# First mixer of a two-layer streaming encoder: the output gates' projection moved from the head into the tiles

## The chip, the cores and the metric

The kernel runs on one core of one Trainium2 chip, in float32 throughout. The metric is the device time of one execution in microseconds. A TensorE matmul is called PE below, VectorE is DVE, ScalarE is ACT, GpSimd is POOL and SyncE is SP; PEld is TensorE's weight load.

## The reference, cut to what matters

The program is one inference step of a trunk with two layers (an mLSTM and retention mixer, then a gated DeltaNet mixer), each followed by a mixture of 32 experts. There are 288 tokens: two prompt tiles of 128 and one sample tile of 32. The change lies in the first mixer:

```python
qa, ka, va, oa, ia, fa, qb, kb, vb, gb = split_cols(h @ w_in, AB_SPLITS)
...
ya, c1, n1, m1 = mlstm_scan(qa, ka, va, ig, lf, c0, n0, m0)
ya = rmsnorm(ya, norm_a) * jax.nn.sigmoid(to_heads(oa, H_A))
qb, kb = rotary(qb, pos), rotary(kb, pos) * DK_B ** -0.5
yb, s1 = retention_scan(qb, kb, vb, s0)
yb = rmsnorm(yb, norm_b) * jax.nn.silu(to_heads(gb, H_B))
y = jnp.concatenate([ya, yb], axis=-1) @ w_out
```

`h` is 288 x 1024 and `w_in` is 1024 x 4104. The projection `h @ w_in` is made in eight pieces of 512 columns: 0 is qa, 1 is ka, 2 is va, 3 is oa (the output gates), 4 is qb, 5 is kb, 6 is vb, 7 is gb.

## The kernel before, in words

**Pieces of weights.** SP loads piece p of `w_in` (2 MB) into slot p mod 4 of the tile `W`. From piece 4 on it waits until the piece that holds the slot has been used: piece 6 needs the use of piece 2, piece 7 that of piece 3, the two halves of `w_out` (pieces 8 and 9) that of pieces 4 and 5, and the first three expert matrices of layer 0 that of pieces 6 and 7. A piece counts as used when its group for tile 1 is complete, which is why the tiles come in the order 0, 2, 1.

**Groups.** Pieces 0 and 1 are projected transposed, channel by channel (`project`). Pieces 2 to 7 are projected token by token (`project_gates`): a group (p, t) multiplies the tokens of tile t with piece p, in 8 steps over the 1024 inputs. For the tiles of 128 tokens a step is one matmul with 512 columns out; for the tile of 32 tokens it is four matmuls of 128 columns. A group goes into one of two PSUM banks that take turns (the lane `background`, banks 4 and 5), and ACT copies it out (`take_tokens`, lines 1228 and 1232), with Sigmoid for piece 3, Silu for piece 7 and a plain copy for the others.

**Order.** In `layer_ab` PE first makes the norm's transposes, pieces 0 and 1, and then the groups of pieces 2 and 3 for all tiles (line 598). ACT marks `z_ready` when it has taken the last of them, and the mLSTM loop over the three tiles starts. Each tile is a chain that goes to and fro between PE, DVE and ACT: a broadcast, a row maximum on DVE, the last row (`last_row`), exponentials on ACT, the scores, their transposes, the reads of the state, the update of the state, and the transposes of the result (`finish_half`). At four places of each tile PE does groups of later pieces, so as to have something to do while the others work. The table `BESIDE` lists, for each tile, what stands at these four places: `[0]` after the broadcast, `[1]` after the last row, `[2]` between the scores and their transposes (inside `half`), `[3]` ahead of `finish_half`. `_LOW` and `_HIGH` are the two halves of a group's 8 steps, `_ALL` is all of them. ACT goes through the same table, taking a group at the place where its last step stands.

After the three tiles a second loop does the retention half in the same manner, with the groups of piece 7 and then the output product in its waits, and the experts of layer 0 follow. Every engine runs its instructions strictly in the order in which they are written.

Of the kernel before, what the change touches and what calls it, by code (L numbers as in the profile page):

```python
# [51 lines left out]
for _n, _w in _SAMPLE_SIZES:  # L52
# [6 lines left out]


_LOW, _HIGH, _ALL = range(0, 4), range(4, 8), range(8)
BESIDE = [[[(4, 0, _LOW)], [(4, 0, _HIGH)], [(5, 0, _LOW)], [(5, 0, _HIGH), (6, 0, _ALL), (4, 2, _ALL)]],
          [[(4, 1, _LOW)], [(4, 1, _HIGH)], [], [(5, 2, _ALL), (5, 1, _ALL)]],
          [[(6, 2, _ALL), (6, 1, _LOW)], [], [], [(6, 1, _HIGH)]]]


SCATTERS = 5
# [61 lines left out]
def trunk(nc, a):  # L129

    with ExitStack() as ctx:
# [36 lines left out]
        def heads4(ap):  # L168
            return ap.rearrange("p (h n) -> p h n", n=P)
# [153 lines left out]
        def _(pe):  # L323
# [83 lines left out]
            def project_gates(t, p, steps, bank):  # L407


                if t == 0 and steps[0] == 0:  # L410
                    piece_in[p % 4].wait(pe, 16)
                if steps[0] == 0:
                    bank = background.open(pe)
                n, c = N_TOK[t], ROW[t]
                w = W[:, p % 4, :].rearrange("p (k n) -> p k n", k=KT)
                for k in steps:
                    if t < 2:
                        last = mm(bank[:n, :], HT[:, k, c:c + n], w[:, k, :], k == 0, k == KT - 1)
                    else:
                        for q in range(4):  # L420
                            last = mm(bank[32 * q:32 * q + n, 0:P], HT[:, k, c:c + n], w[:, k, P * q:P * q + P],
                                      k == 0, k == KT - 1)
                if steps[-1] == KT - 1:
                    background.close(last)
                    if t == 1:
                        piece_done.append((background.full.sem, background.full.made))
                return bank
# [93 lines left out]
            def project_tokens(work):  # L521

                for p, t, steps in work:
                    units[0] = project_gates(t, p, steps, units[0])
# [61 lines left out]
            def cumulate(w):  # L586
                E["lf_ready"].wait(pe)
                bank = L0.open(pe)
                L0.close(mm(bank[:, 0:3 * w], tri_incl, lg[:, 0:3 * w]))

            def layer_ab():
                norm(0)
                small_projection(8, 0, 2, beside=range(1))
                for c in range(1, 8):
                    project(c, L1)
                    if c == 4:
                        cumulate(4)
                project_tokens([(p, t, _ALL) for p in (2, 3) for t in (0, 2, 1)])
                const_in.wait(pe, 16)

                E["z_ready"].wait(pe)
                for t in range(TILES):
                    n, c = N_TOK[t], COL[t]
                    beside = BESIDE[t]
                    bank = L1.open(pe)
# [502 lines left out]
        def _(act):  # L1108
# [53 lines left out]
            def to_tokens(t, groups, free=True):  # L1162
                n = N_TOK[t]
                if not free:
                    E["tile_done"].wait(act)
                for g in groups:
                    bank = L1.take(act)
                    do(nc.scalar.copy(TM[:n, 4 * g:4 * g + 4, :], heads4(bank[:n, :])), L1.taken)
                E["tm_act"].mark(act.nop())
# [38 lines left out]
            def scores_T(n):  # L1208
                bank = L1.take(act)
                do(nc.scalar.copy(ST[:n, :, :n], heads4(bank[:n, :])[:, :, :n]), L1.taken)  # L1210
                E["st_ready"].mark(act.nop())

            def layer_ab():
# [5 lines left out]
                def take_tokens(work):  # L1219

                    for p, t, steps in work:
                        if steps[-1] < KT - 1:
                            continue
                        n, first = N_TOK[t], 4 * (p - 2)
                        func = {3: ACT.Sigmoid, 7: ACT.Silu}.get(p, ACT.Copy)
                        bank = background.take(act)
                        if t < 2:
                            do(nc.scalar.activation(tok[t][:n, first:first + 4, :], heads4(bank[:n, :]), func),
                               background.taken)
                        else:  # L1230
                            for q in range(4):
                                do(nc.scalar.activation(tok[t][:n, first + q, :], bank[32 * q:32 * q + n, 0:P], func),
                                   background.taken if q == 3 else None)

                take_tokens([(p, t, _ALL) for p in (2, 3) for t in (0, 2, 1)])
                E["z_ready"].mark(act.nop())

                for t in range(TILES):
                    n = N_TOK[t]
                    to_tokens(t, (1,), free=t == 0)  # L1240
                    take_tokens(BESIDE[t][0])
                    E["ein_ready"].wait(act)
# [5 lines left out]
                    E["p_ready"].mark(act.nop())  # L1248
                    take_tokens(BESIDE[t][1])
                    take_tokens(BESIDE[t][2])  # L1250
                    scores_T(n)
                    y_squares(n, 0, GAM[0])
                    take_tokens(BESIDE[t][3])
                    y_T(t, 0)
# [1295 lines left out]
```

## Time and profile before

| | |
|---|---|
| median of 3 runs | 1515.1 us (1514.55, 1515.1, 1518.49) |
| the profiled execution's own time | 1517.37 us |
| its span | 1515.5 us |
| mean granted clock of PE | 0.969 |
| PE busy | 1319.7 us, 87% |
| DVE, ACT, POOL busy | 476.4, 248.4, 61.5 us |
| DMA | 454.01 MB, mean 300 GB/s |

The span is what the profiler recorded between the first and the last instruction; the execution took 1.87 us more than it. The page shows the span in 40 slices of about 38 us. The first mixer fills a little more than the first six of them:

```profile
PE   8999889999888797887899878989998888798785
PEclk9999799999999999999899889999999999999999
DMA  9733136999999999999543100047999999999996
```

The digits are tenths: PE's busy share, the clock granted to PE and the share of the DMA engines. The fifth slice of the clock (about 152 to 189 us) is the lowest of the whole program.

### The profile page before, as it was taken

How to read it: one execution, taken by the hardware profiler on the slowest of the kernel's cores; microseconds unless marked ns; L12 is line 12 of the kernel's file. 1: busy time of each engine (PE TensorE's matmuls, PEld its weight loads, DVE VectorE, ACT ScalarE, POOL GpSimd, SP SyncE). 2: the span in 40 equal slices, each digit the busy share in tenths (PEclk: the TensorE clock that was granted, in tenths of full speed). 3: DMA queues.
4: the chain of work that ended last, by engine and by line, in shares of the span. 5: the costliest groups of instructions: out<-in, count | busy, mean ns of one | idle time of the engine just before them, and what ended most of it. 6: DMA issues, size and time to landing. Idle time of an engine off the chain costs nothing.

```text
span 1515.5 us, 35632 instructions
## 1 busy us (share of the span) xinstructions
PE 1319.7 (87%) x15774; PEld 855.0 (56%) x15774; DVE 476.4 (31%) x1244; ACT 248.4 (16%) x634; POOL 61.5 (4%) x99
## 2 busy tenths in 40 slices
PE   8999889999888797887899878989998888798785
PEld 6555547556555454454578567556565465455452
DVE  1033455322132122122254546354232222222132
ACT  2122213101010000101222411233011000000011
POOL 2000103000000000001100001010000000000000
PEclk9999799999999999999899889999999999999999
DMA  9733136999999999999543100047999999999996
GB/s 293 152 86 119 63 118 241 378 399 428 428 429 428 429 428 429 429 429 414 129 157 118 58 4 15 4 179 291 397 402 427 429 428 428 429 429 429 428 428 255
DMA packets 53003, 454.01 MB, mean 300 GB/s; under 512 B 5553, under 2 KB 6097, under 8 KB 28353
## 3 DMA queue, kind: packets, MB, share of 16 engines
q1 hardware_dynamic: 51024, 448.35, 73.2%
q0 software_dynamic: 1904, 4.58, 1.1%
q8 instruction: 58, 0.95, 0.3%
q14 instruction: 17, 0.13, 0.0%
HBM read 449.55 MB, written 3.35 MB: 299 GB/s over the span
## 4 chain that ended last, share of the span: by engine, by line
PE 69%; DMA 19%; DVE 7%; issue 3%; ACT 1%; POOL 0%; DVEq 0%; SPq 0%; ACTq 0%; POOLq 0%
PE bank L325 67%; DMA W<-in_moe_w_up 18%; PE bank L328 2%; DVE zT L2145 1%; DVE zT L2140 1%; DMA conv_sb<-in_conv_state 1%; DVE HN L1444 1%; DVE zT L2150 1%; DVE HN L1464 0%; DMA X<-in_x_prompt 0%; DVE TM L1444 0%; DVE gain L1444 0%; DVE W L1444 0%; DVE W L1464 0%; DVE W L1453 0%
## 5 line engine op out<-in xcount | busy, mean ns | idle before, releaser
L325 PE MATMUL bank<-W,zT 128*32 128x128 f32 (+2 forms) x10304 | 660.3, 404 | 86.2 <-DMA W<-in_moe_w_gate 33.1
L325 PEld LDWEIGHTS bank<-W,zT 128*32 128x32 f32 (+1 forms) x10304 | 388.8, 125 | 323.8 <-DMA W<-in_moe_w_gate 43.7
L2140 DVE TENSOR_TENSOR zT<-zT,bank 128x128 f32<-128x128 f32 x64 | 18.4, 287 | 465.3 <-PE bank L325 465.3
L325 PE MATMUL bank<-W,HT 128*32 128x128 f32 (+1 forms) x768 | 135.4, 387 | 4.2 <-issue 2.4
L325 PE MATMUL bank<-HT,W 128*128 128x288 f32 x512 | 128.9, 412 | 3.1 <-ACT zT L1174 3.1
L1417 ACT COPY zT<-bank 32x256 f32<-32x256 f32 x128 | 46.6, 364 | 448.6 <-PE bank L325 447.0
L325 PEld LDWEIGHTS bank<-HT,W 128*128 128x128 f32 x512 | 97.3, 192 | 31.0 <-ACT zT L1174 3.8
L325 PE MATMUL bank<-zT,HN 128*128 128x128 f32 (+1 forms) x832 | 101.4, 281 | 1.1 <-DVE HN L1444 0.7
L325 PEld LDWEIGHTS bank<-zT,HN 128*128 128x128 f32 (+1 forms) x832 | 95.8, 192 | 8.8 <-issue 7.4
L2150 DVE COPY zT<-bank 32x256 f32<-32x256 f32 x128 | 53.3, 417 | 137.2 <-PE bank L325 135.2
L325 PEld LDWEIGHTS bank<-W,HT 128*32 128x32 f32 (+1 forms) x768 | 61.1, 138 | 57.9 <-issue 54.3
L325 PE MATMUL bank<-zT,HT 128*128 128x512 f32 (+1 forms) x256 | 67.9, 496 | 16.6 <-DVE zT L2150 16.6
L325 PEld LDWEIGHTS bank<-zT,HT 128*128 128x128 f32 (+1 forms) x256 | 25.5, 148 | 58.9 <-issue 46.8
L328 PE MATMUL bank<-const,zT 128*128 128x128 f32 (+4 forms) x116 | 28.9, 312 | 32.9 <-DVE zT L2140 28.1
L1411 ACT ACTIVATE zT<-bank 128x128 f32<-128x128 f32 x64 | 17.7, 277 | 221.6 <-PE bank L325 221.6
L328 PEld LDWEIGHTS bank<-const,zT 128*128 128x128 f32 (+4 forms) x116 | 14.9, 143 | 68.7 <-DVE zT L2140 46.5
L2176 DVE TENSOR_TENSOR X<-X,bank 128x512 f32<-128x512 f32 x64 | 44.0, 687 | 28.0 <-PE bank L325 28.0
L1402 ACT ACTIVATE zT<-bank,gcol 128x128 f32<-128x128 f32 x64 | 18.2, 368 | 159.4 <-PE bank L325 159.4
L2359 POOL TENSOR_SCALAR sm<-sm 128x1 f32<-128x1 f32 (+3 forms) x21 | 3.9, 187 | 714.6 <-ACT zT L1114 477.6
L325 PEld LDWEIGHTS bank<-W 32*32 32x32 f32 (+3 forms) x1304 | 19.6, 111 | 20.5 <-DVEq L1459 13.4
L325 PE MATMUL bank<-W 32*32 32x32 f32 (+3 forms) x1304 | 23.3, 200 | 8.7 <-DVEq L1459 4.4
L325 PE MATMUL bank<-const 128*128 128x128 f32 x188 | 30.4, 320 | 0.0
(278 smaller groups left out, 922.9 us busy)
## 6 DMA issues: line engine op xcount, KB each, us to landing
W<-in_moe_w_down SPq DMA_DIRECT2D x64, 2048.0 KB, 23.3
W<-in_moe_w_gate SPq DMA_DIRECT2D x62, 2048.0 KB, 21.4
W<-in_moe_w_up SPq DMA_DIRECT2D x62, 2048.0 KB, 22.7
W<-in_ab_w_in SPq DMA_DIRECT2D x8, 2048.0 KB, 14.4
W<-in_c_w_in SPq DMA_DIRECT2D x8, 2048.0 KB, 17.1
W<-in_ab_w_out SPq DMA_DIRECT2D x2, 2048.0 KB, 7.9
TM<-in_moe_w_gate SPq DMA_DIRECT2D x2, 2048.0 KB, 20.4
zT<-in_moe_w_up SPq DMA_DIRECT2D x2, 2048.0 KB, 19.1
```

Of the source, the lines that this page charges most:

```text
L325: return nc.tensor.matmul(out, lhsT, rhs, start=start, stop=stop)
L328: return nc.tensor.transpose(out, src, ident[:n, :n])
L1402: nc.scalar.activation(xg[:, k, :], banks[1][:, (k - 4) * P:(k - 3) * P], ACT.Copy, scale=gcol[:, 4 + l, k:k + 1]).then_inc(m["xg_act"] if ...
L1411: nc.scalar.activation(sg[u % 2], banks[2 + u % 2][:, 0:P], ACT.Silu).then_inc(m["silu"], 1)
L1417: ins = nc.scalar.copy(ys[BLK * u:BLK * u + BLK, 256 * c:256 * c + 256], banks[5 + u % 2][BLK * c:BLK * c + BLK, 0:256])
L1444: do(v.tensor_tensor(out, i0, i1, op), event)
L2140: v.tensor_tensor(hid[u % 2], sg[u % 2], banks[u % 2][:, 0:P], ALU.mult).then_inc(m["hidden"], 1)
L2145: v.tensor_copy(hidT[u % 2], banks[4][:, 0:P]).then_inc(m["hiddenT"], 1)
L2150: ins = v.tensor_copy(ys[BLK * u:BLK * u + BLK, 256 * c:256 * c + 256], banks[5 + u % 2][BLK * c:BLK * c + BLK, 0:256])
L2176: v.tensor_tensor(x, x, banks[4 + i][:, :], ALU.add).then_inc(m["added"], 1)
L2359: do(nc.gpsimd.tensor_scalar(src, src, scale, EPS, ALU.mult, ALU.add))
```

## The change

Piece 3, the output gates, no longer stands in the head. Its groups take the places that piece 4 had in the tiles, and what stood there moves later: piece 4 by half a tile to a tile, and so on up to piece 6. Place `[2]` of tile 1 and the places `[1]` and `[2]` of tile 2, which were empty, now hold a group or a part of one. The groups and their sizes are the same; the places and the banks differ.

```diff
-BESIDE = [[[(4, 0, _LOW)], [(4, 0, _HIGH)], [(5, 0, _LOW)], [(5, 0, _HIGH), (6, 0, _ALL), (4, 2, _ALL)]],
-          [[(4, 1, _LOW)], [(4, 1, _HIGH)], [], [(5, 2, _ALL), (5, 1, _ALL)]],
-          [[(6, 2, _ALL), (6, 1, _LOW)], [], [], [(6, 1, _HIGH)]]]
+BESIDE = [[[(3, 0, _LOW)], [(3, 0, _HIGH)], [(4, 0, _LOW)], [(4, 0, _HIGH), (5, 0, _ALL), (3, 2, _ALL)]],
+          [[(3, 1, _LOW)], [(3, 1, _HIGH)], [(4, 2, _ALL), (4, 1, _LOW)], [(4, 1, _HIGH), (6, 0, _ALL)]],
+          [[(5, 2, _ALL), (5, 1, _LOW)], [(5, 1, _HIGH)], [(6, 2, _ALL)], [(6, 1, _ALL)]]]
...
-                project_tokens([(p, t, _ALL) for p in (2, 3) for t in (0, 2, 1)])
+                project_tokens([(2, t, _ALL) for t in (0, 2, 1)])
...
-                take_tokens([(p, t, _ALL) for p in (2, 3) for t in (0, 2, 1)])
+                take_tokens([(2, t, _ALL) for t in (0, 2, 1)])
```

On PE, in the head of the mixer. `bank<-W,HT 128x512` is a step of a group of 128 tokens, `32x128` one of the sample's; the transposes `const,zT` open tile 0. Before:

```order
L325 MATMUL bank2<-HT,W 128x288 x8
L325 MATMUL bank3<-HT,W 128x288 x8
L325 MATMUL bank4<-W,HT 128x512 x8
L325 MATMUL bank5<-W,HT 32x128 x32
L325 MATMUL bank4<-W,HT 128x512 x8
L325 MATMUL bank5<-W,HT 128x512 x8
L325 MATMUL bank4<-W,HT 32x128 x32
L325 MATMUL bank5<-W,HT 128x512 x8
L328 MATMUL bank2<-const,zT 128x128 x4
```

Now:

```order
L325 MATMUL bank2<-HT,W 128x288 x8
L325 MATMUL bank3<-HT,W 128x288 x8
L325 MATMUL bank4<-W,HT 128x512 x8
L325 MATMUL bank5<-W,HT 32x128 x32
L325 MATMUL bank4<-W,HT 128x512 x8
L328 MATMUL bank2<-const,zT 128x128 x4
```

Two groups of 8 and one of 32 matmuls, those of piece 3, are gone from between piece 2 and tile 0.

On PE, the third tile from its last row (`sm,const`) to the transposes of its result (`const,W 128x32`). Before:

```order
L325 MATMUL bank0<-sm,const 128x8
L325 MATMUL bank1<-zT 32x32 x4
L328 MATMUL bank3<-const,HN 32x32 x4
L325 MATMUL bank0<-state2,zT 32x128 x4
L325 MATMUL bank1<-sm,zT 32x1 x4
L325 MATMUL bank0<-zT,HN 32x128 x4
L325 MATMUL bank1<-zT,HN 128x128 x4
L325 MATMUL bank0<-const,HN 128x1 x4
L325 MATMUL bank4<-W,HT 128x512 x4
L328 MATMUL bank2<-const,W 128x32 x4
```

Now:

```order
L325 MATMUL bank0<-sm,const 128x8
L325 MATMUL bank4<-W,HT 128x512 x4
L325 MATMUL bank1<-zT 32x32 x4
L325 MATMUL bank5<-W,HT 32x128 x32
L328 MATMUL bank3<-const,HN 32x32 x4
L325 MATMUL bank0<-state2,zT 32x128 x4
L325 MATMUL bank1<-sm,zT 32x1 x4
L325 MATMUL bank0<-zT,HN 32x128 x4
L325 MATMUL bank1<-zT,HN 128x128 x4
L325 MATMUL bank0<-const,HN 128x1 x4
L325 MATMUL bank4<-W,HT 128x512 x8
L328 MATMUL bank2<-const,W 128x32 x4
```

Four wide matmuls now stand between the last row and the scores (`zT 32x32`), 32 small ones between the scores and their transposes (`const,HN 32x32`), and eight instead of four ahead of the last row shown.

On ACT, the third tile from the copy of its keys (L1168) to the squares of its result (L1197). L1228 and L1232 take groups, L1243 to L1246 are the exponentials. Before:

```order
L1168 COPY TM<-bank2 32x512
L1232 ACTIVATE zT<-bank5 32x128 x4
L1243 ACTIVATE sm<-sm 32x12
L1244 ACTIVATE sm<-sm 128x4
L1246 ACTIVATE W<-W,sm 32x32 x4
L1210 COPY HN<-bank3 32x4x32
L1197 ACTIVATE W,sm<-W 32x128 x4
```

Now:

```order
L1168 COPY TM<-bank2 32x512
L1232 ACTIVATE zT<-bank5 32x128 x4
L1243 ACT_TABLE_LOAD
L1243 ACTIVATE sm<-sm 32x12
L1244 ACTIVATE sm<-sm 128x4
L1246 ACTIVATE W<-W,sm 32x32 x4
L1228 ACTIVATE zT<-bank4 128x512
L1232 ACTIVATE zT<-bank5 32x128 x4
L1210 COPY HN<-bank3 32x4x32
L1197 ACTIVATE W,sm<-W 32x128 x4
```

A table load now stands ahead of the exponentials and two takes stand ahead of the copy of the transposed scores (L1210). In the same way tiles 0 and 1 each have the load of the Sigmoid's table and the take of piece 3 behind their exponentials, and tile 1 has a load of the exponential's table ahead of them. The order on DVE, SP and POOL is the same as before.

## Rows read from the trace of the kernel before

**Rows 1.** The page: busy time of the engines, and the chain that ended last, by engine

```profile
PE 1319.7 (87%) x15774; PEld 855.0 (56%) x15774; DVE 476.4 (31%) x1244; ACT 248.4 (16%) x634; POOL 61.5 (4%) x99
PE 69%; DMA 19%; DVE 7%; issue 3%; ACT 1%; POOL 0%; DVEq 0%; SPq 0%; ACTq 0%; POOLq 0%
```

**Rows 2.** PE by stage (tiles 1, 2, retention tile 0): length, busy, clock, DMA

```profile
117.18:142.95 25.77, 24.15 (x165) 1.00 0.28 93
142.95:169.44 26.49, 21.84 (x150) 0.74 0.28 96
169.44:197.03 27.59, 23.05 (x141) 0.94 0.25 89
```

**Rows 3.** SP's issues by time (start, length), and a piece's time to landing

```profile
17.31 20.42 SPq L2242 DMA_DIRECT2D W<-in_ab_w_in  x3
...
68.92 0.37 SPq L2242 DMA_DIRECT2D W<-in_ab_w_in  x1
...
84.94 0.37 SPq L2242 DMA_DIRECT2D W<-in_ab_w_in  x1
...
241.79 0.33 SPq L2285 DMA_DIRECT2D W<-in_moe_w_gate  x1
...
W<-in_ab_w_in SPq DMA_DIRECT2D x8, 2048.0 KB, 14.4
```

**Rows 4.** PE's timeline, tile 1: scores' transposes, and place [3]

```profile
128.05 0.66 PE L328 MATMUL bank<-const,HN 128*128 128x128 f32 x4 [0.94 <-DVEq L1459]
...
134.09 9.02 PE L325 MATMUL bank<-W,HT 128*32 128x128 f32 x80
```

**Rows 5.** PE's timeline, tile 2, from its last row to place [3]

```profile
149.76 0.38 PE L325 MATMUL bank<-sm,const 32*128 32x8 f32 x2
151.50 0.44 PE L325 MATMUL bank<-zT 128*32 128x32 f32 x8 [1.36 <-DVEq L1459]
153.87 0.39 PE L328 MATMUL bank<-const,HN 32*32 32x32 f32 x4 [1.93 <-DVEq L1459]
154.19 1.92 PE L325 MATMUL bank<-state,zT 128*32 128x128 f32 x8
...
157.04 3.88 PE L325 MATMUL bank<-zT,HN 32*32 32x128 f32 x16 [0.56 <-DVE HN L1444]
160.72 1.70 PE L325 MATMUL bank<-const,HN 32*128 32x1 f32 x8
162.35 5.92 PE L325 MATMUL bank<-W,HT 128*128 128x512 f32 x8
```

**Rows 6.** PE's timeline, the same forms at full clock

```profile
122.54 3.68 PE L325 MATMUL bank<-W,HT 128*128 128x512 f32 x8
...
133.11 1.05 PE L325 MATMUL bank<-const,HN 128*128 128x1 f32 x8 [0.52 <-DVE W L1444]
...
231.20 1.06 PE L325 MATMUL bank<-state,W 128*32 128x128 f32 x8
232.19 2.14 PE L325 MATMUL bank<-zT,HN 32*32 32x128 f32 x16
```

**Rows 7.** ACT's timeline: a table load, a sample's take, tile 2's exponentials

```profile
87.10 1.28 ACT L1243 ACT_TABLE_LOAD   x1
...
146.26 1.17 ACT L1232 ACTIVATE zT<-bank 32x128 f32<-32x128 f32 x4 [1.09 <-PE bank L325]
...
151.97 1.38 ACT L1246 ACTIVATE W<-W,sm 32x32 f32<-32x32 f32 x4
```

**Rows 8.** PE in stretches of 1 us: length, busy, granted clock, DMA

```profile
153.00:154.00 1.00, 0.13 (x3) 0.60 0.00 0
...
166.00:167.00 1.00, 1.00 (x3) 0.57 0.07 10
...
181.00:182.00 1.00, 1.00 (x6) 0.50 0.00 0
```

**Rows 9.** All engines, 120 us of layer 0's experts: PE, PEld, DVE, ACT, POOL, clock, DMA

```profile
420.00:540.00 120.00, 99.90 (x1420) 61.67 (x1421) 28.44 (x69) 11.02 (x34) 0.00 (x0) 0.97 1.01 428
```

## The prediction

> **What bounds the kernel now.** I began with the page. PE is busy 87% of the span and holds 69% of the chain that ended last, with DMA at 19% [rows 1]. That is a mean over stages of different kinds, so I went to the stretch of the change, first by stage, then along PE's timeline, and at each gap to the engine that ended it.
>
> In the tiles of the first mixer PE is nearly always at work. Tile 1 takes 25.77 us with 24.15 busy at full clock; tile 2 takes 26.49 us with 21.84 busy, at a mean clock of 0.74 [rows 2], though it has fewer tokens and less filler. The reader is to see three waits on DVE and ACT there: 0.94 us ahead of the transposed scores of tile 1, which has nothing at place [2] [rows 4], and in tile 2 1.36 us ahead of the scores and 1.93 us ahead of their transposes [rows 5]. In the last of these the clock falls: the mean is 0.60 between 153 and 154 us, in which PE was busy 0.13 us, and the level rises from 1.2 back to 2.4 GHz only between 166 and 167 us [rows 8]. What PE does in between is thin work for 32 tokens and then half a group.
>
> So in this mixer PE's own work bounds, plus the few waits that nothing covers, plus a spell at half clock that follows them.
>
> DMA does not bound here: its share is 0.25 to 0.28 in these stages [rows 2]. In the experts behind it DMA does, at 1.01 of the engines and 428 GB/s [rows 9]; there a shift of the start is what counts.
>
> **The change part by part.**
>
> *The head.* Piece 3's three groups leave it. Their time can be read from SP, which issues piece 6 when the last group of piece 2 is done and piece 7 when the last of piece 3 is: 84.94 - 68.92 = 16.02 us [rows 3]. ACT's mark for the start of the tiles follows the take of piece 2's last group as it followed piece 3's, so tile 0 starts 16.0 us sooner.
>
> *The tiles get it back.* Half a wide group (4 matmuls, two records each) is 3.68 us by its row, overlap included, so some 3.6; eight wide and 32 small ones are 9.02 us [rows 4, 6], so the 32 small ones are about 1.8. Tile 0 holds as much as before (20 wide, 32 small). Tile 1 gets 8 wide ones more (7.2 us), tile 2 gets 8 wide and 32 small (9.0 us). 7.2 + 9.0 = 16.2, the same work as what left the head. By itself the move is worth nothing; the gain is what it covers.
>
> *Tile 1, place [2].* It was empty and now holds 1.8 + 3.6 = 5.4 us against a wait of 0.94. That wait goes: **0.94 us**.
>
> *Tile 2, places [1] and [2].* From the end of the last row (149.76 + 0.38 = 150.14) the scores could start after 1.36 us, and place [1] now holds 3.6: **1.36 us**. The transposes could start at 153.87, that is 3.73 us behind the last row. PE will now come to them after 3.6 + 0.44 (scores) + 1.8 = 5.84 us: **1.93 us**, if nothing new is late. What is late next is ACT. It has a table load of 1.28 us more [rows 7] between DVE's scalars and the exponentials. There is no mark between the take ahead of it and that load, so I count it behind the wait for the scalars, with no cover on ACT. Then the transposes could start after 3.73 + 1.28 = 5.01 us, still 0.83 before PE comes. Behind that ACT takes the 32 small ones, 1.17 us [rows 7], before it may copy the transposed scores. PE asks for that copy only after the transposes and the read of the state with DVE's pass on it, about 2.3 us behind place [2] (0.3 and the 2.0 worked out below), which leaves 1.1 us for a copy of 32x128. So both are covered, but with about a microsecond, not with several. Without that cover I would lose at most the load, 1.28.
>
> The Trainium skill, page "ScalarE: Activation LUTs", section "What ACT_TABLE_LOAD costs", puts a switch of tables at about 2.66 us, load and drain. By that the transposes would be ready after 6.39 us and PE would wait 0.55 us; the sum would be 0.55 us less. The trace shows 1.28 us for the load, with the next instruction free to start right behind it.
>
> *The other table loads.* Four switches are added (Sigmoid in tiles 0 and 1, exponential in tiles 1 and 2) and one, in the head, goes. Those of tiles 0 and 1 stand right behind or well ahead of the exponentials, while PE is in places [1] and [2] (3.6 us or more) and waits for nothing of ACT. I take them at nothing; with their cover gone two would cost 2 x 1.28.
>
> *The clock in tile 2.* With the waits of 1.36 and 1.93 us filled by dense matmuls, I expect no fall at 153. The same forms at full clock: the read of the state 1.06 instead of 1.92, the pair of products 2.14 instead of 3.88, the column sums 1.05 (of 128 rows, the nearest there is) instead of 1.70, half a wide group 3.68 instead of 5.92 [rows 5, 6]. That is 0.86 + 1.74 + 0.65 + 2.24 = **5.5 us**. (So the state's read and DVE's pass, 2.85 us at half clock with the wait of 0.56, are about 2.0.) Its bounds: nothing if the clock falls all the same, and 5.5 if it doesn't; above 5.5 nothing is to be had in this stage. I take 5.5, since retention's tile 2 does the same thin work (the last two of [rows 6]) at full clock, with no long wait ahead of it.
>
> *Queues.* SP's order is unchanged, but its waits move. Piece 7 is now issued when (3,1) is done, in place [1] of tile 1. That is about 117.18 - 16.02 + 9 = 110 us, and a piece lands in 14.4 us [rows 2, 3], so by 125; its first use is near 160. The output weights and the first expert matrices wait for pieces 4 to 7 as before and have tens of microseconds to spare. Piece 4 is used in tile 0's place [2], at about 79, which is 8 us sooner than before; it is the last of the three issued between 17.31 and 37.7 [rows 3], over 40 us ahead, and is there. POOL and DVE keep their order.
>
> *Behind the mixer.* The retention loop is unchanged, and its clock is as it falls: 0.94 in its first tile [rows 2], which is 0.06 x 27.59 = 1.7 us to win or to lose. The experts' stream starts with SP's issue at 241.79 [rows 3], which waits for the end of the mixer, so it starts as much sooner and ends as much sooner. Nothing behind it hangs on a fixed time.
>
> **Sum.** 0.94 + 1.36 + 1.93 + 5.5 = 9.7 us. Against the profiled execution (1515.5 of span and 1.87 around it, 1517.37 in all) that gives 1507.6. That execution was 2.3 us above the median of the runs shown, 1515.1, and I assume that the change does not alter this: **1505.4 us**.
>
> **The rivals.**
>
> *A. As worked out:* 1505.4, with 1.7 us up or down for where the clock falls in retention and 1 us for the medians. Own range 1502.5 to 1507.5.
>
> *B. The clock falls all the same.* Tile 2 still has some 6 us of thin work in one piece between places [2] and [3], with a wait or two in it. For it: in retention's first tile PE was at 1.2 GHz between 181 and 182 us [rows 8] though the waits there were under a microsecond each. Against it: tile 1 had a wait of 0.94 us inside its own chain, and kept the clock [rows 2, 4]. Price: between 1.7 (what retention's first tile loses) and 5.5; the time is 1507.1 to 1510.9. The Trainium skill, page "TensorE: Matmul & The Clock Gate", section "Part 4: PE-mode transpose", says that a transpose doesn't count as a busy engine for the clock as a product does. By that the new stretch would look idler than its busy time, since it begins with transposes (0.39 us by their row), and B would be likelier; but the chain of tile 1 begins with 0.66 us of them at full clock.
>
> *C. Given back in the experts.* They run on DMA, so a sooner start could meet a transfer that is no sooner. For it: DMA at 1.01 [rows 9]. Against it: all of their loads but the first three are issued behind the mixer's end. The time would be that of before, 1515.
>
> *D. The table loads are in the way.* If three of them (tiles 0, 1, 2) held up PE with their whole 1.28 us, it would be 9.7 - 3.8 = 5.9 us: 1509.2. Against it: the cover named above.
>
> *E. Slower.* One long spell at half clock instead of several short ones. Tile 2 shows that PE can stay at half for 13 us when what follows is thin, and the retention loop is thin in places. If the clock fell in the new tile 2 and stayed down, each microsecond of PE's work would cost 0.6 more (5.92 against 3.68). It is slower than before by over 0.3% from 9.7 + 4.5 = 14.2 us of loss, so from 23 us of work at half clock on, and it would be 1520 or more. Against it: it came back within retention's first tile both times, whose mean is 0.94.
>
> **How the numbers follow.** A 0.70, B 0.19, C 0.04, D 0.05, E 0.02. A measurement of this kernel tells about 0.3%, 4.5 us, from no change. A, D and most of B (0.15) are over that: faster 0.90; C and the rest of B are within it: 0.08; slower 0.02. The range runs from A's lower end to B's far one: 1502.5 to 1511.
>
> **What would show each step.** Piece 6 is still issued near 68.9 us and tile 0 starts near 69.7 (head right). Tile 1 starts near 101 and takes 25.8 + 7.2 - 0.9 = 32.0 us; no wait ahead of its transposes. Tile 2 starts near 133 and takes 26.5 + 9.0 - 8.8 = 26.7 us at a clock near 1.00, with no wait ahead of its scores and transposes, and ACT's exponentials (1.38 us before [rows 7]) stand 1.28 us later behind the last row. Retention starts near 160 instead of 169.44. SP's issue of 241.79 comes at about 232, and the experts' DMA share stays at 1.01. The prediction is wrong if tile 2's clock is well below 1 (B), if PE waits on ACT in the tiles (D), or if the shift of 9.7 us is there at 232 and gone at the end (C).

## The result, and the profile after

| | before | after |
|---|---|---|
| median of 17 runs, one chip | 1518.37 us (1512.47 to 1523.18) | 1512.63 us (1505.55 to 1516.96) |
| ratio, 95% interval | | 0.9952 (0.9937 to 0.9967) |
| profiled execution: own time, span | 1517.37, 1515.5 us | 1512.63, 1510.8 us |

The change makes the kernel faster by 0.33 to 0.63%, 5 to 10 us. I had forecast 9.7 us and a time of 1505.4. The time lies above the range, which ended at 1511. The kernel before was also slower in its 17 runs (1518.4) than in the three I had (1515.1).

The times of the kernel after fall into two groups: seven from 1505.55 to 1507.24 us, ten from 1512.32 to 1516.96. The profiled execution is one of the second group.

The page after, the busy times and the chain that answer to [rows 1]:

```profile
PE 1317.1 (87%) x15774; PEld 854.1 (57%) x15774; DVE 476.6 (32%) x1244; ACT 252.2 (17%) x637; POOL 61.4 (4%) x99
...
PE 69%; DMA 19%; DVE 7%; issue 3%; ACT 2%; POOL 0%; DVEq 0%; SPq 0%; ACTq 0%; POOLq 0%
```

ACT's busy time rose by 3.8 us, three table loads of 1.28, and PE's fell by 2.6, since less of its work ran at half clock. Shares like these don't say where in the program 5 us went.

PE by stage after: tile 1, tile 2, retention's tile 0 (length, busy, granted clock, DMA), against [rows 2]:

```profile
102.30:133.89 31.59, 30.91 (x180) 1.00 0.58 124
133.89:163.44 29.55, 28.04 (x230) 0.88 0.32 106
163.44:191.03 27.59, 23.05 (x141) 0.94 0.26 88
```

SP's issues of piece 6, piece 7 and the first expert matrix behind the mixer, against [rows 3]:

```profile
70.06 0.37 SPq L2242 DMA_DIRECT2D W<-in_ab_w_in  x1
...
111.37 0.37 SPq L2242 DMA_DIRECT2D W<-in_ab_w_in  x1
...
235.79 0.33 SPq L2285 DMA_DIRECT2D W<-in_moe_w_gate  x1
```

The account of the two profiled executions, in us gained:

| place | forecast | measured |
|---|---|---|
| head: start of tile 0 | 16.0 | 14.9 (85.75 to 70.86) |
| tile 1 | 0.9 - 7.2 | 25.77 - 31.59 = -5.8 |
| tile 2 | 8.8 - 9.0 | 26.49 - 29.55 = -3.1 |
| retention | 0 | 0 (27.59 both times) |
| end of the mixer (SP's issue) | 9.7 | 241.79 - 235.79 = 6.0 |
| span | 9.7 | 1515.5 - 1510.8 = 4.7 |

PE's timeline of tile 2 after, against [rows 5]:

```profile
140.70 0.38 PE L325 MATMUL bank<-sm,const 32*128 32x8 f32 x2
141.02 3.70 PE L325 MATMUL bank<-W,HT 128*128 128x512 f32 x8
...
146.76 0.29 PE L328 MATMUL bank<-const,HN 32*32 32x32 f32 x4
146.98 1.06 PE L325 MATMUL bank<-state,zT 128*32 128x128 f32 x8
...
148.97 2.36 PE L325 MATMUL bank<-zT,HN 32*32 32x128 f32 x16 [0.71 <-DVE HN L1444]
151.13 1.77 PE L325 MATMUL bank<-const,HN 32*128 32x1 f32 x8
152.83 9.45 PE L325 MATMUL bank<-W,HT 128*128 128x512 f32 x16
```

The waits of 1.36 and 1.93 us are gone; neither the scores nor the transposes (146.76) have one. But the last rows are long again: 1.77 where full clock has 1.05, and 9.45 for eight wide matmuls where retention has 7.13. PE in stretches of 1 us (length, busy, clock, DMA) shows why:

```profile
150.00:151.00 1.00, 1.00 (x9) 0.85 1.07 406
151.00:152.00 1.00, 1.00 (x7) 0.50 0.90 324
...
157.00:158.00 1.00, 1.00 (x3) 0.74 0.12 23
158.00:159.00 1.00, 1.00 (x3) 1.00 0.00 0
```

The clock fell between 150 and 151 us, behind the reads of the state and the wait of 0.71 us, though of the ten microseconds ahead PE had been busy throughout in all but that one (148 to 149), and came back 7 us later. This is what the prediction called rival B.

### The profile page after: what moved, and what is told of

It is laid out like the page before. It is cut to its first block, busy times and chain, and to the rows that moved or that the text cites. A ratio compares the mean times of both kernels' runs of the same rounds, so it can differ in the third digit from the quotient of the medians.

```text
span 1510.8 us, 35635 instructions
## 1 busy us (share of the span) xinstructions
PE 1317.1 (87%) x15774; PEld 854.1 (57%) x15774; DVE 476.6 (32%) x1244; ACT 252.2 (17%) x637; POOL 61.4 (4%) x99
## 4 chain that ended last, share of the span: by engine, by line
PE 69%; DMA 19%; DVE 7%; issue 3%; ACT 2%; POOL 0%; DVEq 0%; SPq 0%; ACTq 0%; POOLq 0%
PE bank L325 67%; DMA W<-in_moe_w_up 18%; PE bank L328 2%; DVE zT L2145 1%; DVE zT L2140 1%; DMA conv_sb<-in_conv_state 1%; DVE zT L2150 1%; DVE HN L1444 1%; DVE HN L1464 0%; DMA X<-in_x_prompt 0%; DVE TM L1444 0%; DVE gain L1444 0%; DVE W L1464 0%; DVE W L1453 0%; DVE W L1448 0%
## 5 line engine op out<-in xcount | busy, mean ns | idle before, releaser
L328 PE MATMUL bank<-const,zT 128*128 128x128 f32 (+4 forms) x116 | 28.1, 302 | 32.9 <-DVE zT L2140 28.1
```

The lines of the kernel that those rows point to most:

```text
L328: return nc.tensor.transpose(out, src, ident[:n, :n])
```

## The experiments

Each kernel was profiled once and timed beside the kernel before on the same chip; a ratio is its time over that of the kernel before, with a 95% interval. Tile 2 is measured from the transposes of its keys to the first product of the retention loop. By this measure it takes 26.06 us before and 29.11 after.

**1. Is the shortfall the clock in tile 2? `again`, the changed kernel once more.**

> The changed kernel once more, for a second profile and more times. In its first profile tile 2 took 29.6 us (133.9 to 163.4) instead of the 26.7 forecast, with PE at half clock from about 151.3 to 157.5. Theory T1 (the missing part of the gain is this fall, in the thin work between places [2] and [3], and it comes or not from run to run): tile 2 takes 26.7 us if PE's clock stays at 1.0 in it, and 28 to 30 if it falls, and the stages ahead of it are as in the first profile within 0.1 us. Theory T2 (the shortfall is a fixed cost of the new order): tile 2 takes 29.6 again whatever the clock does. Time 0.993 to 0.997 of before.

Tile 2 took 29.10 us, with the clock at 1.2 GHz from about 151 to 158 us as before:

```profile
134.97:164.07 29.10, 27.60 (x226) 0.88 0.31 103
```

Ratio 0.9954 (0.9939 to 0.9969). Because the clock fell once more, this run did not separate the theories. It shows that the stages repeat: tile 0 31.92 us and tile 1 31.53, against 31.93 and 31.54.

**2. Tile 2's places emptied, `tile2_empty`.**

```diff
-          [[(5, 2, _ALL), (5, 1, _LOW)], [(5, 1, _HIGH)], [(6, 2, _ALL)], [(6, 1, _ALL)]]]
+          [[(5, 2, _ALL), (5, 1, _LOW)], [], [], [(5, 1, _HIGH), (6, 2, _ALL), (6, 1, _ALL)]]]
```

> As the changed kernel, but places [1] and [2] of tile 2 are empty and their groups stand in place [3]. The waits of 1.36 and 1.93 us are back in tile 2. T1 and my sum: the clock falls for certain, ahead of the thin work, and stays down through it; tile 2 is longer than in the changed kernel by 3.3 us and, where that one keeps its clock, by 5 us more: about 35 us. Of the forecast gain only tile 1's 0.9 us is left, ratio to before 0.999. T2: only the 3.3 us come back, tile 2 takes about 33 us whatever the clock, ratio 0.997.

Tile 2 took 35.46 us at a mean clock of 0.81; the stage expected was 35. PE's timeline:

```profile
142.55 0.44 PE L325 MATMUL bank<-zT 128*32 128x32 f32 x8 [1.35 <-DVEq L1459]
146.20 0.39 PE L328 MATMUL bank<-const,HN 32*32 32x32 f32 x4 [3.21 <-DVEq L1459]
...
154.68 14.07 PE L325 MATMUL bank<-W,HT 128*128 128x512 f32 x88
```

The second wait is 3.21 us, not 1.93: with the cover gone the added table load is paid in full, 1.93 + 1.28. So without cover the load costs its length in the trace, 1.28 us, and no more, and place [2] had hidden it. Of 6.35 us more than in the changed kernel, the two waits are 4.56; the remaining 1.8 I put down to a longer spell at half clock (144 to 158 us).

The ratio was 0.9977 (0.9964 to 0.9991), better than the 0.999 I expected. The profile shows 3.0 us of it in the stages behind: retention took 26.26 us for its first tile and 42.96 for the rest, without a fall of the clock, against 27.59 and 44.66. Nothing is changed there, and one profile doesn't tell how often it goes that way.

**3. The thin work cut in two, `split_thin`.**

```diff
-          ... [(6, 2, _ALL)], [(6, 1, _ALL)]]]
+          ... [(6, 2, _ALL)], [(6, 1, _HIGH)]]]
+WITHIN = {2: [(6, 1, _LOW)]}
...
                         last = mm(bank[:n, h:h + 1], q(h), nstate[t // 2][:, h:h + 1])
                     L0.close(last)
+                    project_tokens(WITHIN.get(t, ()))
```

> As the changed kernel, but the first half of group (6,1) stands in tile 2 inside the thin work, between the reads of the state and the product with the transposed scores, and only the second half in place [3]. Same work, one more place. T1: the thin work is cut in two by 3.6 us of dense matmuls, the clock stays at 1.0 through tile 2, the wait of 0.7 us there goes too, and tile 2 takes 26.0 us; the time is 3 us (0.2%) below the changed kernel's on the mean. T2: tile 2 is shorter only by the 0.7 us wait, about 29 us.

Tile 2 took 25.24 us at full clock:

```profile
146.93 3.70 PE L326 MATMUL bank<-W,HT 128*128 128x512 f32 x8
150.56 2.14 PE L326 MATMUL bank<-zT,HN 32*32 32x128 f32 x16
152.54 0.96 PE L326 MATMUL bank<-const,HN 32*128 32x1 f32 x8
...
133.06:158.30 25.24, 24.51 (x226) 1.00 0.33 112
21.00:238.00 217.00, 205.69 (x1246) 1.00 0.49 137
```

(The last two rows are stretches.) The same products are back to 2.14 and 0.96 us. The tile is 3.9 us shorter than in the changed kernel with the same work: 0.7 is the wait, 3 the clock. Ratio 0.9923 (0.9909 to 0.9937), against 0.9954 for `again` on the same chip. T2 falls: there is no fixed cost of 3 us in the new order.

**4. No table switches, `no_switch`.** The kernel leaves out the Sigmoid of the output gates, so its results are not the program's:

```diff
-                        func = {3: ACT.Sigmoid, 7: ACT.Silu}.get(p, ACT.Copy)
+                        func = {7: ACT.Silu}.get(p, ACT.Copy)
```

> As the changed kernel, but the output gates are taken with a plain copy instead of the Sigmoid, so that no table is switched in the three tiles (the Sigmoid is left out). If the table loads cost anything in the tiles (a part of T2), tile 2's transposes come sooner or the tiles are shorter by up to 1.28 us each. By T1 and my sum they are covered: tiles 0 and 1 take the same within 0.1 us, and tile 2 differs only by its clock.

Tiles 0 and 1 took 31.92 and 31.53 us, as with the switches, so these cost nothing. Tile 2 took 27.68 us, with a shorter spell at half clock (152.0 to 155.4): here the clock fell only in the wide matmuls, 0.7 us behind the thin work. Ratio 0.9935 (0.9912 to 0.9957), which overlaps that of `again`.

**5. The kernel before once more, `before_again`.**

> The kernel before, once more, for a second profile. Theory T1 (where the clock falls differs from one execution of the same kernel to the next, and this is what spreads the times): the stages that keep the clock repeat to 0.1 us, those in which it falls do not (start-up, tile 2, retention's first and second tile), and the sum of these differences is the difference of the spans to within 1.5 us. In tile 2 the clock falls in every execution, since nothing covers the waits: 25 to 27 us. Theory T3 (the first profile's falls are a property of the program): all stages repeat to 0.1 us.

Tiles 0 and 1 repeated: 31.93 and 25.71 us, against 31.92 and 25.71. Tile 2 took 25.77, with a fall from 154 to 168 us. The ratio to the other runs of the kernel before was 1.0013 (0.9996 to 1.0029), as it should be. But retention kept its clock this time. PE by stage (tile 2, retention's tile 0, its rest):

```profile
144.58:170.35 25.77, 21.13 (x146) 0.74 0.30 98
170.35:196.61 26.26, 21.72 (x141) 1.00 0.27 94
196.61:239.58 42.97, 39.27 (x165) 1.00 0.24 99
```

The first profile has 27.59 and 44.66 for the last two. So the same kernel gains or loses 3.0 us in retention from one execution to the next, and T3 falls. Tile 2's fall was there both times. My forecast that the stages' differences add up to the span's to within 1.5 us failed: the mixer ended 2.1 us sooner than in the first profile and the span was 1.7 us longer. The rest, 3.8 us, is in the layers behind.

**6. The waits filled and nothing moved, `before_busy`.** This is the kernel before with idle products, whose results nothing reads:

```diff
                     project_tokens(beside[1])
+                    meanwhile(6 if t == 2 else 0, L1)
...
                 project_tokens(beside)
+                meanwhile(8 if mlstm and t == 2 else 0, L1)
```

`meanwhile(n, lane)` is already in the kernel: n products of 128x128 from constants into a free bank.

> The kernel before with 6 and 8 idle products (128x128, results unread) in places [1] and [2] of tile 2, and no group moved. They take 1.4 and 1.9 us, so they fill the waits of 1.36 and 1.93 us and shorten nothing by themselves. T1 (the clock's part of my sum, 5.5 us, is real but hangs on whether the thin work behind the waits keeps its clock): tile 2 takes 26.06 - 5.5 = 20.6 us if the clock holds, and about 24 if it falls in the thin work as in the changed kernel; never 26. T4 (the waits and not the clock are what costs): tile 2 stays at 26 us. Ratio to before 0.997 by T1, 1.000 by T4.

```profile
150.75 1.60 PE L325 MATMUL bank<-const 128*128 128x128 f32 x12
152.29 0.44 PE L325 MATMUL bank<-zT 128*32 128x32 f32 x8
152.66 2.05 PE L325 MATMUL bank<-const 128*128 128x128 f32 x16
...
160.18 6.75 PE L325 MATMUL bank<-W,HT 128*128 128x512 f32 x8
```

Tile 2 took 24.03 us. The products fill the time of the two waits and shorten no chain, and yet the stage is 2 us shorter, since the fall comes at 159.5 instead of 153 us and lasts 7 us instead of 14. The ratio was 0.9931 (0.9915 to 0.9947), 10 us, far more than these 2. The profile has 4 to 8 us of it in the second layer, from SP's first issue of a piece of `c_w_in` to that of the first output tile: 815.1 us, where eight of the nine other profiles to that point had 819 to 823 and the ninth 817.5. Nothing is changed in that layer, so I ran the kernel again.

**7. `before_busy2`, the same kernel.**

> before_busy once more: the kernel before with idle products in places [1] and [2] of tile 2. Its first profile shows tile 2 only 2 us shorter than before's, and its second layer 4 us shorter than any other's, though nothing is changed there, while its times were 10 us below before's. If the second layer's length is a matter of where the clock falls in that execution (T1), this profile shows it at 817 to 823 us and the ratio to before is 0.994 to 0.997; if idle work in tile 2 does something to the second layer (T5), it is 815 again and the ratio 0.993.

Ratio 0.9950 (0.9932 to 0.9969), and the second layer took 817.9 us. Tile 2 took 22.39, with a short fall, but retention had both its falls this time (27.59 and 44.66 us). That is what I had written down for T1, and I took T5 for refuted. It was too early, as the last run shows: 817.9 us is at the low edge of what the kernels without idle products take there.

**8. The same work spread over tile 2, piece 3 left in the head: `tile2_spread`.**

```diff
-          [[(6, 2, _ALL), (6, 1, _LOW)], [], [], [(6, 1, _HIGH)]]]
+          [[(6, 2, _ALL), (6, 1, range(0, 1))], [(6, 1, range(1, 3))], [(6, 1, range(3, 5))], [(6, 1, range(5, 8))]]]
```

> The kernel before with the same work in tile 2, but group (6,1) spread over all its places: 1 step in [0], 2 in [1], 2 in [2], 3 in [3]; piece 3 stays in the head. 1.8 us each in [1] and [2] cover 1.36 and nearly all of 1.93. If it is the filling of tile 2's waits that pays and not the gates' move, tile 2 takes 26.06 - 3.3 = 22.8 us where the clock falls in the thin work by 5.5 us, and 19 to 20 where it holds or falls late. If the move out of the head counts by itself, this does not reach it. Ratio 0.995 to 0.997.

```profile
143.29:163.94 20.65, 19.14 (x146) 0.83 0.39 123
```

Tile 2 took 20.65 us instead of 26.06, between the two values I had named, with a fall from 155 to 162 us that began in the thin products. Ratio 0.9951 (0.9930 to 0.9972), the same within the intervals as that of the change that this case is about. One line of the table, with no gate moved, is worth about as much.

**9. Idle products in the short waits, `hold`.** The changed kernel, with 3 idle products in tile 2's wait of 0.71 us and 3 at each of the two short waits in every tile of the retention loop. These waits are 0.8 us in the two prompt tiles, but 0.45 and 0.43 in the sample's:

```diff
                         last = mm(bank[:n, h:h + 1], q(h), nstate[t // 2][:, h:h + 1])
                     L0.close(last)
+                    meanwhile(3 if t == 2 else 0, L1)
...
                 project_tokens(beside)
+                meanwhile(3 if f and not delta else 0, L1)
...
+                    meanwhile(3, L1)
                     E["qkT_dve"].wait(pe)
```

> The changed kernel with 3 idle products (128x128, results unread, 0.26 us each) in tile 2's wait of 0.71 us between the reads of the state and the product with the transposed scores, and 3 in each of the waits of 0.8 us in the retention loop (ahead of the scores and ahead of their transposes). No group moves and no wait gets shorter. Theory T1 (PE's clock falls where thin work has waits in it, and this is what is missing from my sum): tile 2 keeps the clock and takes 26.2 us (29.1 in the two profiles of the changed kernel), the fall behind retention's first waits (174 to 178 us there) goes, the one behind the wait of 2.87 us stays; ratio to before 0.992. T2 (fixed cost): nothing gets faster, ratio 0.995 or worse.

```profile
147.70 0.94 PE L325 MATMUL bank<-const 128*128 128x128 f32 x6
148.57 2.14 PE L325 MATMUL bank<-zT,HN 32*32 32x128 f32 x16
150.55 1.04 PE L325 MATMUL bank<-const,HN 32*128 32x1 f32 x8
151.52 7.13 PE L325 MATMUL bank<-W,HT 128*128 128x512 f32 x16
...
133.83:159.82 25.99, 25.19 (x233) 1.00 0.35 113
...
218.67 0.94 PE L325 MATMUL bank<-const 128*128 128x128 f32 x6
...
219.90 0.94 PE L325 MATMUL bank<-const 128*128 128x128 f32 x6
```

Tile 2 took 25.99 us, the 26.2 of my sum, and retention's first tile 26.25; only the fall behind the wait of 2.87 us stayed (186 to 191 us). Ratio 0.9899 (0.9875 to 0.9923), and its six times lie within 1.8 us of each other (1502.42 to 1504.17). So 21 products that compute nothing took 0.5% of the time off the changed kernel, by the two ratios. Not all of them are free: in the sample's tile of the retention loop (the last two rows) three products are longer than the wait, and the rest of the loop took 45.40 us instead of 44.66, 0.7 us more. And the clock doesn't account for all of the gain: tile 2 is 3.1 us shorter and retention's first tile 1.3, less those 0.7, and the second layer was again at its low end, 815.1 us.

**10. A late wait, `split_late2`,** built on `split_thin`. In retention's first tile DVE and PE wait for the gate groups (7,2) and (7,1), which only later tiles need; both waits now stand behind that tile's result:

```diff
-                    if not t:
-                        E["z_ready"].wait(dve)
                     head_norm(t, (1,), (4, 20), 1, src=tok[t])
+                    if not t:
+                        E["z_ready"].wait(dve)
...
                         project_tokens([(7, 2, _ALL), (7, 1, _ALL)])
-                        E["z_ready"].wait(pe)
                     finish_half(t, 1)
+                    if not t:
+                        E["z_ready"].wait(pe)
```

> split_thin, and in the retention loop's first tile the wait for the later gate groups (7,2) and (7,1) stands behind the transposes of that tile's result instead of ahead of its last product on DVE; that product needs only (7,0). In the kernel before, PE waits 2.87 us there and the clock falls behind it (1.7 us). Expected by T1: that wait goes down to under 0.5 us and the fall at about 190 us goes with it; 3 us less than split_thin where that one also keeps its clock, 4.5 where it does not. Ratio to before 0.989 to 0.991.

```profile
182.67 0.60 PE L329 MATMUL bank<-const,W 128*128 128x128 f32 x4
183.63 7.13 PE L326 MATMUL bank<-W,zT 128*128 128x512 f32 x16 [0.36 <-ACTq L1270]
...
216.73 3.50 PE L326 MATMUL bank<-zT,HN 32*32 32x128 f32 x16
```

The wait of 2.87 us is 0.36, and no fall follows it. But in this execution the clock fell at two other places, from 169 to 173 and from 217 to 224 us (the last row, 3.50 us where full clock has 2.14), so the mixer ended 2.0 us later than in the profile of `split_thin` (SP's issue at 229.59 against 227.61); its second layer took 817.5 us against 820.8. Ratio 0.9882 (0.9863 to 0.9902), just below the 0.989 to 0.991 expected. The time is clearly below that of `split_thin`, but the one profile doesn't show the gain in the stage where it was made.

**11. Both, `late_hold`.**

> The fastest kernel so far (split_late2) with the same 3 idle products in each of the short waits of the retention loop. T1: the falls in the retention loop (169 to 173 and 217 to 224 us in its profile) go, which is worth 1.3 and 3.9 us in an execution that has them; retention's first tile 23.2 us, the rest of the loop 42.9; ratio to before 0.986 to 0.988. T2: no faster than split_late2, 0.988 to 0.989.

```profile
21.00:226.00 205.00, 199.76 (x1145) 1.00 0.48 127
```

The first mixer runs at full clock from 21 us to its end, and retention's first tile takes 23.22 us. The rest of the loop took 44.30 us and not the 42.9 expected: 0.7 of it is the idle products in the sample's tile. Median 1499.54 us (1497.93 to 1502.66) against 1518.95 for the kernel before on the same chip; ratio 0.9879 (0.9854 to 0.9904). It has the lowest median of all and beats both kernels. Its interval overlaps that of `split_late2`, so what the idle products add there stays open.

**12. What the move alone is worth, `spread_hold`:** `hold` with piece 3 back in the head and tile 2 as in `tile2_spread`.

> The kernel before with piece 3 still in the head, group (6,1) spread over the four places of tile 2 as in tile2_spread, and the idle products of hold. It differs from hold only in the move of the gates out of the head. Theory T6 (the move pays only for the wait in tile 1 and a little in tile 2; the rest of the gain is tile 2's filling, to be had with work that was there already): tile 1 takes 25.7 us against hold's 31.5 with 7.2 us more work in it, so 1.4 more; tile 2 takes 17.8 at full clock against hold's 26.0 with 9.0 more work, so 0.8 more; the mixer ends 2 us later than hold's and the ratio to before is 0.991. Rival (the move itself is worth more, by 5 us or so): ratio 0.994 or worse.

Ratio 0.9928 (0.9906 to 0.9950), against 0.9899 (0.9875 to 0.9923) for `hold`; the interval holds both 0.991 and the rival's 0.994. Tile 1 took 25.71 us (with `hold`'s extra 7.2 it would be 32.9, where `hold` has 31.52), so the move is worth 1.4 us there, as expected. Tile 2 took 19.27, and `hold` 25.99 with 9.0 more work in it, but with a fall from 156 to 160 us:

```profile
156.00:157.00 1.00, 1.00 (x2) 0.77 0.00 0
```

The wait of 0.71 us was filled here as in `hold`, and the clock fell all the same, 0.7 us behind the thin work. The intervals overlap, so what the move is worth in all stays open; the stages show 1.4 us of it in tile 1.

**13. Idle products where they can't touch tile 2, `shift`.** The changed kernel with 21 idle products of 32x32 at the start of the second layer:

```diff
+                for _ in range(21):
+                    mm(banks[3][0:32, 0:32], ones[0:32, 0:32], ones[0:32, 0:32])
                 norm(8)
```

> The changed kernel with 21 idle products of 32x32 at the very start of the second layer, in PE's wait for the last expert's result; they take about 0.7 us there. Nothing else differs: tile 2 and the retention loop are the changed kernel's. In all five profiles with idle products in the first layer, the second layer's mixer (first piece to the first expert matrix) took 289.1 to 292.0 us and PE's waits named issue in it were 2.5 to 5.1 us; in the nine without, 292.9 to 296.0 and 6.0 to 7.7. Theory T7 (instructions that are added ahead of a stretch of hundreds of small matmuls shift the points at which PE runs out of instructions in it; the idle products of hold did two things at once): this kernel shows 2.5 to 5 us of these waits and a mixer of 289 to 292 us, and its ratio to before is 0.992 to 0.994. T1 alone (the second layer merely scatters with the clock): 6 to 7.7 us of issue waits, 293 to 296 us, ratio 0.995.

The second layer's mixer took 291.5 us and the ratio was 0.9926 (0.9903 to 0.9948), both as T7 says; the interval overlaps that of the changed kernel (0.9937 to 0.9967), whose two profiles have 292.9 (`after`) and 295.7 us (`again`) for that mixer. Tile 2 took 29.13 us, with its fall (149 to 157), as in the changed kernel. PE's waits in the second half of that mixer which the profile puts down to issue (us, times, longest), of `again` and of `shift`:

```profile
PE bank L325 <- issue: 6.9, 7, 1.6
```

```profile
PE bank L325 <- issue: 4.7, 7, 1.4
```

Such a wait stands in the middle of a run of small matmuls, where nothing is waited for. In `again` PE's timeline reads

```profile
883.05 0.42 PE L325 MATMUL bank<-W,HT 128*32 128x128 f32 x6
884.94 1.67 PE L325 MATMUL bank<-W,HT 128*32 128x128 f32 x26 [1.47 <-issue]
```

and in `shift`

```profile
886.81 0.84 PE L325 MATMUL bank<-W,HT 128*32 128x128 f32 x19
888.67 0.63 PE L325 MATMUL bank<-W,HT 128*32 128x128 f32 x13 [1.02 <-issue]
```

The first cuts a group of 32 behind its 6th record, the second behind its 19th. `before`, `split_thin` and `again` are all cut behind the 6th, `hold` and `shift`, which both have 21 products more, behind the 19th. Counted from the program's first matmul record, the waits stand behind the same numbers of records, to within one, whatever was added ahead: behind 8244 and 8626 in all fifteen traces, behind 8499 in fourteen, behind 8371 in eight, so some 127 apart. So the wait belongs to a point of the instruction stream, and what is added ahead moves another part of the program to it. Over all fifteen profiles these waits are 6.0 to 7.7 us in the nine without added products and 2.5 to 4.8 in the six with them, and the mixer takes 292.9 to 296.0 (mean 294.5) and 289.1 to 292.0 us (mean 290.5). Between `again` and `shift` the waits are 2.2 of the 4.2 us; the other 2 are PE's busy time, at a mean clock of 0.95 instead of 0.93.

## Why the prediction was wrong, step by step

*The head* held: the interval between the uses of pieces 2 and 3 is the shift. Tile 0 came 14.9 us sooner instead of 16.0, as the clock at the start was lower in that execution (mean 0.93 over the first 70.86 us, 0.98 before), and piece 6 was issued at 70.06 instead of 68.92. In `shift`, where the clock of that stretch was 0.98, tile 0 starts at 69.67 us, 16.1 sooner.

*The tiles' work and tile 1* held: 31.59 us against 32.0 forecast. The gain there was 1.4, not 0.94: eight wide matmuls cost 7.1 rather than 7.2, and I put the rest, 0.3, down to overlap at the joints of the longer runs. Tile 0 holds 24 wide matmuls in both kernels, not the 20 that I had counted; the sum doesn't use the number.

*The waits of tile 2* held: 1.36 and 1.93 us went, and the added table load was hidden. `tile2_empty` showed its price without cover, 1.28 us. The Trainium skill (page "ScalarE: Activation LUTs", section "What ACT_TABLE_LOAD costs") puts a switch of tables at about 2.66 us, the load and a drain. That is not what this kernel pays: in the profile after, ACT's next instruction starts 0.01 us behind the load,

```profile
142.41 1.28 ACT L1243 ACT_TABLE_LOAD   x1 [4.03 <-DVE sm L1453]
143.70 0.21 ACT L1243 ACTIVATE sm<-sm 32x12 f32<-32x12 f32 x1
```

*The step that failed is the clock's term, taken at its upper bound of 5.5 us.* Tile 2 took 29.55 us instead of 26.7: 2.9 were missing, so the term was 2.6. I had put the fall down to the two long waits and taken retention's tile 2 as a sign that thin work keeps its clock by itself. The profiles show that it may or may not. With the long waits filled and the wait of 0.71 us open, the clock fell in tile 2's thin work or up to 0.7 us behind it in all seven profiles: three of the changed kernel's first mixer (`after`, `again`, `shift`), `no_switch`, `tile2_spread` and both of `before_busy`. With dense work in that wait it kept its level in four (`split_thin`, `split_late2`, `hold`, `late_hold`) and fell in one, `spread_hold`, 0.7 us behind the thin work. What the fall costs is shown by the same work with and without it: tile 2 takes 29.1 us with it and 26.0 in `hold`. That the 0.71 us wait sets it off is likely and not shown: it can come without it. I had this as rival B, with the right price (1.7 to 5.5 us) and a chance of 0.19, which was too small: the evidence against it was one execution's.

The Trainium skill's rule that a transpose doesn't count as a busy engine as a product does (page "TensorE: Matmul & The Clock Gate", section "Part 4: PE-mode transpose") would have made B likelier, which is how it came out. No run here separates transposes from thin products: both stand in the same stretch.

*The base.* I took the median of three runs, 1515.1. The median of 17 was 1518.37, so 3.3 us of any statement on absolute time were open before the change was looked at, and the range, 1502.5 to 1511, had no room for that. It took both errors to leave the range: with only the base wrong the time would have been 1508.7 us, with only the clock's term wrong 1508.3. Of the gain, 5.7 us by the medians instead of 9.7, the clock's term explains 2.9 of the 4.0 missing.

*Behind the mixer* the shift was handed on: from SP's issue behind the mixer to the first piece of layer 1, the experts of layer 0 took 449.2 us before and 449.0 after. The second layer scatters: 817.5 to 823.4 us from its first piece to the first output tile in nine profiles of kernels that are the same there to the last instruction. 819.0 before and 820.5 after explain the 1.3 us that are missing between the mixer's end (6.0) and the span (4.7).

*The price of the clock* was nearly misread in the experiments too. `hold` gained 0.5% on the changed kernel, and I had it down as the clock's. Against `shift`, which has the same number of added products and none of the clock's relief, it has 0.9899 to 0.9926, 4 us, and the two profiles show 3.7: 3.1 in tile 2 and 1.3 in retention's first tile, less 0.7 for the products that are longer than their waits. The two intervals overlap, so the ratios alone don't show this. The other half lies in the second layer, in the waits named issue and the clock around them. The same holds for `before_busy`, `late_hold` and `spread_hold`; `split_thin`, `tile2_spread` and `split_late2` add no products and are free of it.

*The two groups of times* lie some 7 us apart. What the clock takes in the first mixer where it falls everywhere is 2.9 in tile 2, 1.3 and 1.7 in retention and 1.1 at the start, 7.0 together, and the seven shorter executions have a mean granted clock of 0.971 to 0.976, the ten others 0.966 to 0.971. That fits, but no execution of the lower group was profiled, so it is argued and not shown. The six executions of `again`, 1511.19 to 1515.37 us, all belong to the upper group.

## What to carry to other kernels

Filling a wait of PE has two prices, the wait itself and the clock behind it, and the second hangs on everything thin that follows, not on the wait alone. Where thin work has a wait in it, put dense work into that wait, even work that computes nothing, but no longer than the wait (three products in waits of 0.45 and 0.43 us cost 0.7), and look at the granted clock of the stretch rather than at the busy share. Before moving work across stages, spread what is there: one line that spread a group over four places was worth about as much as the move.

Take a stage's clock from several profiles before it becomes a term of a sum, put the scatter of the base into the range, and look in a stage that was not touched before a gain is put down to the one that was.

## What the runs showed of the hardware that I had not expected

PE's clock fell from 2.4 to 1.2 GHz between 150 and 151 us in the changed kernel, though PE had been idle for only 0.71 us since its last row at 140.7; the six microseconds ahead of the fall were small matmuls of 32 tokens. And where it falls is not a property of the program: the same retention loop took 26.26 and 42.97 us in one execution of the kernel before and 27.59 and 44.66 in another.

PE stops for 0.3 to 1.8 us at fixed points of a long run of small matmuls, some 127 matmul records apart, without waiting for anything that the profile's views name. The six profiles with small products added ahead of the run have 4 us less in the second layer's mixer on the mean (290.5 against 294.5 us); with 21 products of 0.7 us, as in `shift`, it took 291.5 us. That PE's instruction transfers are the cause is argued and not shown. For it speaks, besides the even spacing, that the DMA queue of instructions moves one packet of 16 KB for each of the five such waits between 876 and 898 us in `again` and in `shift`, beginning 1.1 to 1.6 us behind the end of PE's wait.
